# Taking 33 matmuls with unused results out of an eight-core encoder layer

### What does this kernel compute?

```python
def reference(x, mem, ...):
    h = rmsnorm(x, norm_mix_g)                                    # x: (1, 512, 1024) float32
    aq, ak, av, dq, dk, dv, dz, db, da, mq, gates = split(h @ w_in)
    y_attn = windowed_gqa(rmsnorm(aq), rmsnorm(ak), av, sink, rel_bias_table)    # 8 heads, |i-j| <= 128
    y_dn   = deltanet_branch(dq, dk, dv, dz, db, da, ...)         # two chunked scans, triangular solves
    y_mem  = memory_cross_attention(mq, rmsnorm(mem), mem_w_kv, ...)             # 4 heads, 256 keys
    g_attn, g_dn, g_mem = split(sigmoid(gates))
    merged = g_attn * (y_attn @ w_br_attn) + g_dn * (y_dn @ w_br_dn) + g_mem * (y_mem @ w_br_mem)
    x = x + merged @ w_out
    h = rmsnorm(x, norm_ffn_g)
    u_gate, u_val = split(dwconv3(h @ ffn_w_up) + ffn_conv_b)     # 2 x 2816 columns
    return x + (silu(u_gate) * u_val) @ ffn_w_down
```

### What does the change do?

The helper `keep_clock`, its table of counts and its calls are taken out. By the table and the order of steps this is 33 matmuls of each core: `mkT` 4, `aT` 2, `mtrans` 4, `mout` 3, the two `attn_p` 12, the two `attn_o` 6, `zT` 2. The table's entry for `oT` had no effect, as that step never calls the helper. All else, the order of steps and the waits among it, stays as it is.

```diff
--- before.py
+++ after.py
@@ -208,9 +208,6 @@
 KEEP_LAST = 18
 
 
-KEEP_CLOCK = {"attn_p": 2, "mtrans": 2, "mkT": 2, "aT": 2, "attn_o": 3, "mout": 3, "zT": 2, "oT": 4}
-
-
 PARTS = dict({kind: 6 for kind in ("aq", "mq", "dq", "z", "gate", "by", "mkv")}, akv=12)
 PIECE_US = {"akv": 7.8}
 
@@ -806,15 +803,9 @@
 
                 pe.wait_ge(d_free[f % D_N], f // D_N + 1)
 
-            def keep_clock(bank):
-
-                for _ in range(KEEP_CLOCK.get(st[0], 0)):
-                    mm(bank[0:T, :], hown_hi[:, 0, 0:T], hown_hi[:, 0:8, 0:64], start=True, stop=True)
-
             def transposes(f, sources, perm, rows):
 
                 bank = d_claim(f)
-                keep_clock(bank)
                 for i, src in enumerate(sources):
                     last = nc.tensor.transpose(bank[:, i * rows:(i + 1) * rows], src, perm)
                 last.then_inc(d_full, 1)
```

### What did one profiled run look like?

The page is one execution under the profiler, slowest core; times in us unless marked ns, Lnnn a source line. Parts: engine busy times, 40 slices in busy tenths (PEclk is TensorE's granted clock), DMA queues, the critical chain, the costliest instruction groups (busy, mean ns, idle before and its releaser), DMA issues.

```text
span 558.4 us, 14469 instructions; the slowest of 8 cores (549.3 to 558.4 us)
## 1 busy us (share of the span) xinstructions
PE 473.5 (85%) x6112; PEld 332.2 (59%) x6112; DVE 328.5 (59%) x639; ACT 245.2 (44%) x448; POOL 142.7 (26%) x194
## 2 busy tenths in 40 slices
PE   1659966938998797988986997989999599899997
PEld 1558965936766775776753674757666234455531
DVE  1940649291264567778456758577867435898530
ACT  4710686334352353343542522544441515998520
POOL 0230001125049137339388017201301000000000
PEclk9778988776699798999998999889999799999999
DMA  8950221110251123322431221275869588999993
GB/s 201 343 178 1 77 76 38 39 38 1 75 184 48 40 83 110 114 79 75 129 116 39 80 77 40 77 234 185 254 220 337 182 251 300 342 320 335 335 318 126
DMA packets 23733, 85.10 MB, mean 152 GB/s; under 512 B 2649, under 2 KB 3569, under 8 KB 23541
## 3 DMA queue, kind: packets, MB, share of 16 engines
q1 hardware_dynamic: 23669, 84.18, 46.3%
HBM read 83.63 MB, written 0.27 MB: 150 GB/s over the span
## 4 chain that ended last, share of the span: by engine, by line
PE 68%; DVE 12%; issue 7%; ACT 7%; DMA 3%; POOL 2%; SPq 0%; DVEq 0%; ACTq 0%; POOLq 0%
PE g_bank L904 18%; PE g_bank L866 7%; PE g_bank L882 5%; PE g_bank L893 4%; PE g_bank L829 3%; PE d_bank L996 3%; DVE dnc L1655 3%; PE d_bank L819 3%; PE d_bank L966 2%; ACT w_hi L1333 2%; DVE w_lo L1592 2%; PE d_bank L1009 2%; PE d_bank L1014 2%; PE g_bank L888 2%; PE d_bank L1035 2%
## 5 line engine op out<-in xcount | busy, mean ns | idle before, releaser
L1592 DVE TENSOR_TENSOR w_lo<-raw,w_hi 128x1024 fp32r<-128x1024 f32 x52 | 67.4, 1298 | 62.8 <-ACT w_hi L1333 62.8
L2118 POOL TENSOR_TENSOR nm<-nn,cst 128x256 f32<-128x256 f32 x72 | 55.0, 764 | 66.0 <-PE d_bank L968 40.8
L1333 ACT CAST w_hi<-raw 128x1024 fp32r<-128x1024 f32 x52 | 54.3, 1045 | 37.5 <-PE g_bank L904 22.8
L1655 DVE SCALAR_TENSOR_TENSOR dnc<-g_bank,par,dnc 128x270 f32<-128x270 f32 x64 | 28.9, 494 | 42.6 <-ACT dnc L1379 41.7
L1893 DVE TENSOR_TENSOR yx<-yx,d_bank 128x512 f32<-128x512 f32 x48 | 30.7, 680 | 14.4 <-PE d_bank L1009 14.4
L882 PE MATMUL g_bank<-hT_hi,w_hi 128*128 128x274 f32 x128 | 30.1, 320 | 5.9 <-DVE dnc L1655 4.5
L882 PE MATMUL g_bank<-hT_lo,w_hi 128*128 128x274 f32 x128 | 29.3, 313 | 0.0
L882 PE MATMUL g_bank<-hT_hi,w_lo 128*128 128x274 f32 x128 | 29.1, 312 | 0.0
L966 PEld LDWEIGHTS d_bank<-yx,nm 64*64 64x64 f32 x480 | 17.4, 140 | 19.6 <-issue 15.8
L904 PE MATMUL g_bank<-w_hi,hown_hi 128*66 128x512 f32 (+1 forms) x62 | 28.6, 462 | 0.0
L966 PE MATMUL d_bank<-yx,nm 64*64 64x64 f32 x480 | 21.3, 230 | 8.4 <-issue 4.6
(11 more groups left out here) (410 smaller groups left out, 1256.0 us busy)
## 6 DMA issues: line engine op xcount, KB each, us to landing
raw<-in_stream SPq DMA_DIRECT2D x77, 512.0 KB, 4.2
raw_more<-in_stream SPq DMA_DIRECT2D x27, 512.0 KB, 6.5
raw_late<-in_stream SPq DMA_DIRECT2D x25, 512.0 KB, 6.3
raw_chain<-in_stream SPq DMA_DIRECT2D x15, 512.0 KB, 6.7
xt<-in_xs SPq DMA_DIRECT2D x5, 512.0 KB, 10.6
cst<-in_consts SPq DMA_DIRECT2D x1, 1776.5 KB, 19.2
mx<-in_mem SPq DMA_DIRECT2D x1, 1024.0 KB, 7.6
bias<-bias_rows SPq DMA_DIRECT2D x1, 664.1 KB
```

Source lines behind the costliest of these rows:

```text
L1333: copy(hi_of(u), raw_of(u)).then_inc(hi_made, 1)
L1592: v.tensor_tensor(lo_of(u), raw_of(u), hi_of(u).bitcast(F), ALU.subtract).then_inc(lo_made, 1)
L1655: ins = v.scalar_tensor_tensor(y, g_filled(fg + b)[:, j:j + n], param("conv", j * 12 + (c + 4) % 12), y, ALU.mult, ALU.add)
L2118: say(g_.tensor_tensor(nm[:, b, l % 2], nn[:, b], four(pair_mask(l)), ALU.mult), nm_made)
```

### How long did it take before?

| what | value |
|---|---|
| time, median of 3 runs | 555.8 us (555.22 to 557.45) |
| the profiled execution's own time | 560.18 us |
| span of its slowest core (core 1) | 558.4 us |
| spans of the 8 cores | 549.3 to 558.4 us |
| granted TensorE clock, mean of each core | 0.901 to 0.941 |
| TensorE matmul busy, slowest core | 473.5 us (85%) |
| VectorE, ScalarE, GpSimd busy | 328.5, 245.2, 142.7 us |
| TensorE in the chain that ended last | 68% |

### Did it help?

About level: a run takes 0.49% less time than it did.

| | before | after |
|---|---|---|
| time, median of 20 runs each | 557.08 us | 554.38 us |
| ratio of after to before, 95% interval | | 0.9951 [0.9932, 0.9969] |
| profiled execution's own time | 560.18 us | 554.19 us |
| span of its slowest core (core 1 in both) | 558.4 us | 552.2 us |
| spans of the 8 cores | 549.3 to 558.4 us | 546.0 to 552.2 us |

The kernel became about 0.5% faster: by the ratio 557.08 x 0.0049 = 2.7 us. The forecast was 3.0 us, to 552.8 us from a median of 555.8 us; the kernel before had a median of 557.08 us over more runs.

A forecast was written before the change was run, and what follows sets the result against it. Between 268 and 365 us it took TensorE's fixed order, busy some 85%, and waits for VectorE, ScalarE or GpSimd as the bound. 9.4 - 4.0 - 2.4 = 3.0 us gain, so 555.8 - 3.0 = 552.8 us, range 547 to 560 us.

The forecast's parts named there:

- Nearly all of them lie on the path, 9.4 us: Between 268 and 365 us, the 33 matmuls hold 9.7% of 97 us in the chain of waits: gross gain 9.4 us.
- Waits give 4 us back: Without the matmuls that cover another engine's bank move-outs, the waits behind start sooner and last longer: an estimated 4 us lost.
- The wait behind the last two unused matmuls: The 2.15 us wait at 363.39 us, just behind the last two fillers, was said to be able to grow.
- One or two more clock drops, 2.4 us: With TensorE less busy, the granted clock falls once or twice more, 1.35 us for a drop to 0.55; 2.4 us in all.
- The likeliest outcome forecast: Whole kernel faster by over 0.5%, chance 0.43; within 0.5% had 0.33 and slower by over 0.5% had 0.24.
- The shift survives to the end: Behind 365 us transfers follow the release of buffers, so the 3.0 us shift should mostly last to the kernel's end.
- The strongest way to the other side, the clock: Shorter TensorE bursts bring six more drops, 8.1 us, and longer waits take 4 us: kernel ends 2.7 us later, 558.5 us.

### Why was the prediction nearly right, and which terms were off?

The change took 33 matmuls out whose results nothing uses. The kernel became 2.7 us faster (ratio 0.9951), where their own time was about 7.9 us. The main cause of so small a gain is that 11 of them, at the second attention step and the gates' transposes, gave nothing: TensorE stood waiting for ScalarE and VectorE there, the wait grew, and the clock then fell to half for the matmuls behind it. The other 22 gave the whole gain, about 2.6 us, which is half of their own 5.3 us: the rest went to longer waits and, less surely, to clock. In spans of cores whose mean granted clock was 0.91 or more, all on one chip: with the late 11 kept and the 22 out, 548.4 us; with all out 548.2 us; with the kernel before 551.1 us; with only the late 11 out 551.8 us. Below, the early stretch is the one with the 22 and the late stretch the one with the 11, both measured between the same real matmuls in each trace; clock lost is one minus the granted share, times the length.

The three windows of core 6, first the kernel before, then after (the attention step; the gates' transposes, the wait and the level step; the pieces of products behind it):

```profile
...
345.67:354.98 9.31, 9.31 (x156) 6.41 (x154) 5.40 (x13) 3.83 (x6) 1.88 (x3) 0.84 0.21 67
354.98:361.39 6.41, 4.27 (x86) 3.38 (x85) 4.06 (x6) 4.14 (x8) 0.67 (x2) 1.00 0.42 133
361.39:365.77 4.38, 4.38 (x84) 2.91 (x83) 2.81 (x5) 2.22 (x3) 0.00 (x0) 1.00 0.99 386
...
```

```profile
...
342.70:350.04 7.34, 7.16 (x147) 5.25 (x146) 5.38 (x13) 2.89 (x5) 1.27 (x2) 0.83 0.21 74
350.04:357.94 7.90, 4.86 (x88) 3.75 (x83) 4.57 (x6) 4.98 (x9) 1.27 (x2) 0.84 0.54 197
357.94:364.22 6.28, 6.28 (x84) 4.32 (x83) 3.70 (x6) 2.21 (x3) 0.00 (x0) 0.66 0.66 205
...
```

The first window, from which 9 matmuls are gone, is 2.0 us shorter. The second grew by 1.5 us though 2 are gone from it, and the third by 1.9 us with the same work. What changed, beside a wait that is longer by 0.9 us (3.0 instead of 2.1 us of the second window without a matmul), is PEclk (the sixth value behind the length): 1.00 and 1.00 before, 0.84 and 0.66 after. 0.66 over 6.28 us is 2.1 us of clock lost, about the 1.9 us by which the window is longer. The list of waits of the kernel after, core 6, 340 to 372 us, has the wait in the second window:

```profile
...
PE d_bank L956 <- DVE S L1915: 2.4, 1, 2.4
...
```

Point by point:

- "Nearly all of them lie on the path, 9.4 us" was the right mechanism with too large a term. The sum took the times between ends in the chain of waits, 0.285 us each. Taken out, ten of them shortened their surroundings, where no wait changed, by 0.24 us each (the first six 8.09 to 6.66 us; four in front of the memory transposes 8.03 to 7.07 us), and doubled, the 22 added 0.23 us each. 33 x 0.24 = 7.9 us, if the others are worth the same. The Trainium skill, "TensorE: Matmul & The Clock Gate", section "Wait — 56ns, not 53.3ns?", has 215.7 ns between matmuls of 512 columns at full clock; the trace before has 0.24 us at the least and 0.29 us in the median between the starts of two unused ones in a row, and 0.24 us in the median between their ends. By the page's figure, an estimate, the term would be 7.1 us, still lower.
- "Waits give 4 us back" was too large. TensorE waited 1.3 us longer in the early stretch (11.3 us, the mean of three profiles with the 22 out, against 10.0 us of two with them in) and 1.0 us in the late one (3.3 us, three profiles with the 11 out, against 2.3 us, two with them in): 2.3 us in all. The wait behind the last two unused matmuls, named as one that can grow, did: with a short one in front of it, it went from 2.1 to 3.0 us on every core. Another is plain: 0.84 us in front of the last transposes of the first attention step, where VectorE has to empty a bank; it stands in every kernel that has the matmuls there out and in none that has them in.
- "One or two more clock drops, 2.4 us" was too small and of the right kind. The clock lost rose from 2.7 to 3.9 us in the early stretch and from 1.8 to 4.1 us in the late one, by the same profiles: 3.5 us. The late part repeats in every core. The early part is not settled: it varies from core to core within one execution (0 to 3.9 us before, 0.5 to 5.4 us after), and a fourth profile with the 22 out, that of the kernel with 8 matmuls in a later wait, has 2.3 us in the mean of its eight cores, no more than before.
- The terms measured give 7.9 - 2.3 - 3.5 = 2.1 us, and the stretches themselves 2.6 - 0.6 = 2.0 us (2.6 and 2.4 us with that fourth profile); the forecast was 9.4 - 4.0 - 2.4 = 3.0 us. Two terms too large and one too small nearly cancelled, and that the sum came so near the measured 2.7 us is luck. The likeliest outcome forecast, faster by over 0.5% (chance 0.43), was missed by a hair: 0.49% lies within 0.5% (chance 0.33).
- "The shift survives to the end" held: the part behind was 180.8 us before and 180.5 us after, and 180.1 to 180.3 us in the other kernels with matmuls taken out.
- The strongest way to the other side, the clock, is what the late part did by itself, in small: with the late 11 alone out nothing was gained, and cores took 0.7 us more. In the forecast six drops were the bad case; 3.5 us is under three drops of 1.35 us.

That the clock was the cause, and not the longer wait alone, is shown by the kernel with all 33 out and 8 matmuls put into the wait itself. They took time in which TensorE waited anyway: the late stretch fell from 21.0 to 18.9 us, and the spans from 548.2 to 546.6 us. The wait did not end sooner for it. Here are the second window, cut where the level step behind the wait starts, and the third, core 6, first the kernel after, then the kernel with the 8:

```profile
...
350.04:356.39 6.35, 3.31 (x55) 2.51 (x50) 3.15 (x5) 4.98 (x9) 1.27 (x2) 0.93 0.50 179
356.39:357.94 1.55, 1.55 (x33) 1.24 (x34) 1.43 (x2) 0.00 (x0) 0.00 (x0) 0.50 0.67 270
357.94:364.22 6.28, 6.28 (x84) 4.32 (x83) 3.70 (x6) 2.21 (x3) 0.00 (x0) 0.66 0.66 205
...
```

```profile
...
353.52:359.82 6.30, 5.20 (x63) 3.49 (x58) 3.10 (x5) 4.98 (x9) 1.27 (x2) 1.00 0.52 163
359.82:360.73 0.91, 0.91 (x34) 0.75 (x34) 0.91 (x2) 0.00 (x0) 0.00 (x0) 1.00 0.74 234
360.73:365.10 4.37, 4.37 (x84) 2.92 (x84) 3.05 (x6) 2.22 (x3) 0.00 (x0) 1.00 0.95 330
...
```

Up to the end of the wait both take the same time, 6.35 and 6.30 us. What lies behind it takes 1.55 us at a granted clock of 0.50 and 0.91 us at 1.00, and the third window 6.28 us at 0.66 and 4.37 us at 1.00. The 2.6 us between the two kernels on this core are thus nearly all clock. The longer wait costs time too, but filling it with unused matmuls doesn't give that back. The Trainium skill, "TensorE: Matmul & The Clock Gate", section "What's actually happening", describes a half rate after idleness and a full rate after activity; the trace of the kernel after agrees: on its slowest core 0.51 was granted in the 3 us behind a stretch in which TensorE was busy for 0.54 us of 3.

### What carries over to other kernels?

Work that only keeps an engine busy is worth what stands behind it, and is judged place by place: where the engine has other work to do it costs its full issue time (0.24 us each here), close in front of a wait it can pay for itself by holding the clock, as the late 11 did (nine of them held 2.0 us of the first window, and all of it came back behind), and inside the wait it was free. So the place to try first is inside the wait, after the bank is claimed and before the semaphore that ends the wait; one such place was tried here, with one count of 8. Aligning two traces by the order of the instructions that both have shows where a change of half a per cent arises, where the time of the whole kernel took 20 runs each to show that it is there. It tells as much as repeats allow: the late stretch came out at 21.0, 21.0 and 21.4 us in three executions with the 11 out, the early one at 75.0 to 77.0 us in four with the 22 out.

### What did the hardware show that was not expected?

- A wait of 2.4 us, with one of 0.5 us shortly in front, went with a clock of 0.84 over its window and 0.66 over the next (core 6): half speed set in before the wait was over. In three executions with the 11 out, one of them with the other 22 in, no core of eight escaped a loss there. With the 11 unused matmuls in front and a wait of 2.1 us the clock stayed at 1.00 behind it on 7 of 8 cores before, and on 5 of 8 with the other 22 out. With all 33 out and 8 matmuls inside the wait it stayed at 1.00 on 8 of 8.
- Doubling the unused matmuls lengthened the part behind all of them by 2.6 us, nearly all of it waiting. No run explains it.
- The first part of the kernel, which the change doesn't touch, took 263.4 to 268.3 us on the eight cores of one execution of the kernel after, with 27 to 36 us of clock lost in it: the cores differ by more than the whole effect of the change.
